# Convolution taps placed inside the GLU matmul loop, and attention scores issued in pairs

### Which function is being tuned?

```python
u = rms_norm(h, g_norm)
q, k, v, gate_a, cu, gate_c = split(u @ w_in)            # 2048 -> 7168
a = softmax(s[:, 0]) - lam * softmax(s[:, 1])            # two score maps of 64 dimensions per head
o_att = rms_norm(a @ v, g_subln) * (1 - lam_init) * silu(gate_a)
ca, cb = split(cu)
g = ca * sigmoid(cb)                                     # GLU, 1024 channels
c = causal_dwconv(concat([conv_hist, g]), w_dw) + b_dw   # 31 taps per channel
o_conv = (silu(layer_norm(c, g_cln, b_cln)) @ w_pw) * silu(gate_c)
h = h + concat([o_att, o_conv]) @ w_out
h = h + sigmoid(rms_norm(h, g_ple) @ w_pg) * (p_l @ w_ple)
```

### Which lines change?

Attention: the loop issues `stage_a` for two blocks (m=0 and m=1 of one key block) and then `stage_b` for the two blocks of the pair before. Convolution: the decode history is loaded, transposed, multiplied and summed (30 taps) before the GLU loop; the taps of a channel group, with the decode tokens' last tap, come inside the GLU loop directly behind that group's GLU output, and ScalarE writes them to `cT`. The squares and the sums for the layer norm come after the loop, and the squares are taken from `cT`.

```diff
                 n_it = len(its)
-                for ix in range(n_it + LA):
-                    if ix < n_it:
-                        stage_a(ix)
-                    if ix - LA >= 0:
-                        stage_b(ix - LA)
+                for p_ in range(n_it // 2 + 1):
+                    if 2 * p_ < n_it:
+                        stage_a(2 * p_)
+                        stage_a(2 * p_ + 1)
+                    if p_ >= 1:
+                        stage_b(2 * (p_ - 1))
+                        stage_b(2 * (p_ - 1) + 1)
...
             gate_mult(3072, oT)
 
+            for b in range(NS):
+                S.dma("sp", lambda e, b=b: e.dma_start(out=sct[:], in_=state_conv[b, :, :]), writes=["sct"])
+                pi = next_ps()
+                pv = ps[pi][:, 0:240].rearrange("p (c k) -> p c k", k=30)
+                S.group("pe", [lambda e, oc=oc, pv=pv: e.transpose(pv[:, oc, :], sct[:, oc * 128:(oc + 1) * 128],
+                                                                    identf[0:30, 0:30]) for oc in range(8)],
+                        reads=["sct", "identf"], writes=[PK(pi)])
+                S.op("act", lambda e, b=b, pv=pv: e.activation(out=histT[:, :, b, 0:30], in_=pv, func=AF.Copy),
+                     writes=[PK(pi), "histT"])
+            S.op("dve", lambda e: e.tensor_tensor(out=histT[:, :, :, 0:30], in0=histT[:, :, :, 0:30],
+                                                  in1=wdw[:, :, 0:30].unsqueeze(2).to_broadcast([128, 8, 8, 30]), op=ALU.mult),
+                 reads=["wdw"], writes=["histT"])
+            S.op("dve", lambda e: e.tensor_reduce(out=csum[:], in_=histT[:, :, :, 0:30], axis=AX.X, op=ALU.add),
+                 reads=["histT"], writes=["csum"])
+
+            st_chunks = [(0, 512), (512, 512), (1024, NS)]
+
+            def conv_taps(oc):
+                a = acc[oc % 2]
+                ak = ("acc", oc % 2)
+                S.op("dve", lambda e: e.tensor_scalar(
+                    out=a[:, 0:S_OWN], in0=gT[:, oc, 2:2 + S_OWN], scalar1=wdw[:, oc, 0:1], scalar2=vecs[:, 0, oc:oc + 1],
+                    op0=ALU.mult, op1=ALU.add), reads=[("gT", oc), "wdw", "vecs"], writes=[ak])
+                for k in range(1, 31):
+                    S.op("dve", lambda e, k=k: e.scalar_tensor_tensor(
+                        out=a[:, 0:S_OWN], in0=gT[:, oc, 2 + k:2 + k + S_OWN], scalar=wdw[:, oc, k:k + 1],
+                        in1=a[:, 0:S_OWN], op0=ALU.mult, op1=ALU.add), reads=[("gT", oc), "wdw"], writes=[ak])
+                S.op("dve", lambda e: e.scalar_tensor_tensor(
+                    out=a[:, S_OWN:NTOK], in0=gT[:, oc, 32 + S_OWN:32 + S_OWN + NS], scalar=wdw[:, oc, 30:31],
+                    in1=csum[:, oc, :], op0=ALU.mult, op1=ALU.add), reads=[("gT", oc), "csum", "wdw"], writes=[ak])
+                S.op("dve", lambda e: e.tensor_scalar(
+                    out=a[:, S_OWN:NTOK], in0=a[:, S_OWN:NTOK], scalar1=vecs[:, 0, oc:oc + 1], scalar2=None, op0=ALU.add),
+                    reads=["vecs"], writes=[ak])
+                S.op("act", lambda e: e.activation(out=cT[:, oc, :], in_=a[:, :], func=AF.Copy),
+                     reads=[ak], writes=[("cT", oc)])
+
             glu_chunks = [(0, 512), (512, 512), (1024, 32 + NTOK - 1024)]
...
                         S.op("dve", lambda e, pa_=pa_, i=i, N=N, oc=oc, u0=u0: e.tensor_tensor(
                             out=gT[:, oc, u0:u0 + N], in0=ps[pa_][:, 0:N], in1=tmpf[i][:, 0:N], op=ALU.mult),
                             reads=[("tmpf", i)], writes=[PK(pa_), ("gT", oc)])
+                    conv_taps(oc)
...
-            for b in range(NS):
-                S.dma("sp", lambda e, b=b: e.dma_start(out=sct[:], in_=state_conv[b, :, :]), writes=["sct"])
-                pi = next_ps()
-                pv = ps[pi][:, 0:240].rearrange("p (c k) -> p c k", k=30)
-                S.group("pe", [lambda e, oc=oc, pv=pv: e.transpose(pv[:, oc, :], sct[:, oc * 128:(oc + 1) * 128],
-                                                                    identf[0:30, 0:30]) for oc in range(8)],
-                        reads=["sct", "identf"], writes=[PK(pi)])
-                S.op("act", lambda e, b=b, pv=pv: e.activation(out=histT[:, :, b, 0:30], in_=pv, func=AF.Copy),
-                     writes=[PK(pi), "histT"])
-            S.op("dve", lambda e: e.tensor_copy(out=histT[:, :, :, 30], in_=gT[:, :, 32 + S_OWN:32 + S_OWN + NS]),
-                 reads=[("gT", oc) for oc in range(8)], writes=["histT"])
-            S.op("dve", lambda e: e.tensor_tensor(out=histT[:], in0=histT[:],
-                                                  in1=wdw[:].unsqueeze(2).to_broadcast([128, 8, 8, 31]), op=ALU.mult),
-                 reads=["wdw"], writes=["histT"])
-            S.op("dve", lambda e: e.tensor_reduce(out=csum[:], in_=histT[:], axis=AX.X, op=ALU.add),
-                 reads=["histT"], writes=["csum"])
-
             ps_s1 = [next_ps(), next_ps(), next_ps()]
             ps_s2 = [next_ps(), next_ps(), next_ps()]
-            st_chunks = [(0, 512), (512, 512), (1024, NS)]
-            POOL_CH = {}
-            order = [6, 7, 0, 1, 2, 3, 4, 5]
-
-            def conv_taps(oc):
-                eng = "pool" if oc in POOL_CH else "dve"
-                a = POOL_CH.get(oc, acc[oc % 2])
-                ak = ("accp", oc) if oc in POOL_CH else ("acc", oc % 2)
-                S.op(eng, lambda e: e.tensor_scalar(
-                    out=a[:, 0:S_OWN], in0=gT[:, oc, 2:2 + S_OWN], scalar1=wdw[:, oc, 0:1], scalar2=vecs[:, 0, oc:oc + 1],
-                    op0=ALU.mult, op1=ALU.add), reads=[("gT", oc), "wdw", "vecs"], writes=[ak])
-                for k in range(1, 31):
-                    S.op(eng, lambda e, k=k: e.scalar_tensor_tensor(
-                        out=a[:, 0:S_OWN], in0=gT[:, oc, 2 + k:2 + k + S_OWN], scalar=wdw[:, oc, k:k + 1],
-                        in1=a[:, 0:S_OWN], op0=ALU.mult, op1=ALU.add), reads=[("gT", oc), "wdw"], writes=[ak])
-                S.op(eng, lambda e: e.tensor_scalar(
-                    out=a[:, S_OWN:NTOK], in0=csum[:, oc, :], scalar1=vecs[:, 0, oc:oc + 1], scalar2=None, op0=ALU.add),
-                    reads=["csum", "vecs"], writes=[ak])
-
-            def conv_follow(oc, first, last):
-                a = POOL_CH.get(oc, acc[oc % 2])
-                ak = ("accp", oc) if oc in POOL_CH else ("acc", oc % 2)
+            for oc in range(8):
                 i = oc % 2
-                S.op("act", lambda e: e.activation(out=cT[:, oc, :], in_=a[:, :], func=AF.Copy),
-                     reads=[ak], writes=[("cT", oc)])
-                S.op("act", lambda e: e.activation(out=sqb[i][:, :], in_=a[:, :], func=AF.Square),
-                     reads=[ak], writes=[("sqb", i)])
+                S.op("act", lambda e, oc=oc, i=i: e.activation(out=sqb[i][:, :], in_=cT[:, oc, :], func=AF.Square),
+                     reads=[("cT", oc)], writes=[("sqb", i)])
                 for ci, (t0, N) in enumerate(st_chunks):
                     S.group("pe", [
-                        lambda e, ci=ci, t0=t0, N=N: e.matmul(ps[ps_s1[ci]][:, 0:N], onesb[:], cT[:, oc, t0:t0 + N],
-                                                              start=first, stop=last),
-                        lambda e, ci=ci, t0=t0, N=N: e.matmul(ps[ps_s2[ci]][:, 0:N], onesb[:], sqb[i][:, t0:t0 + N],
-                                                              start=first, stop=last)],
+                        lambda e, ci=ci, t0=t0, N=N, oc=oc: e.matmul(ps[ps_s1[ci]][:, 0:N], onesb[:], cT[:, oc, t0:t0 + N],
+                                                                     start=(oc == 0), stop=(oc == 7)),
+                        lambda e, ci=ci, t0=t0, N=N, oc=oc, i=i: e.matmul(ps[ps_s2[ci]][:, 0:N], onesb[:], sqb[i][:, t0:t0 + N],
+                                                                          start=(oc == 0), stop=(oc == 7))],
                         reads=[("cT", oc), ("sqb", i), "onesb"], writes=[PK(ps_s1[ci]), PK(ps_s2[ci])])
-
-            for oc in range(8):
-                conv_taps(oc)
-                conv_follow(oc, first=(oc == 0), last=(oc == 7))
             for ci, (t0, N) in enumerate(st_chunks):
                 S.op("act", lambda e, ci=ci, t0=t0, N=N: e.activation(out=mu[:, t0:t0 + N], in_=ps[ps_s1[ci]][:, 0:N],
                                                                      func=AF.Copy, scale=1.0 / 1024),
```

### What does the profiler show before the change?

One profiled execution on the slowest core, in us unless ns is written; L12 is line 12 of the kernel. 1 busy time (PEld: TensorE's weight loads), 2 busy tenths in 40 slices (PEclk: granted clock), 3 DMA queues, 4 the chain that ended last, 5 costly groups with the idle time before them and its releaser, 6 DMA issues.

```text
span 3278.9 us, 23398 instructions; the slowest of 8 cores (3250.6 to 3278.9 us)
## 1 busy us (share of the span) xinstructions
PE 1585.3 (48%) x7140; PEld 666.1 (20%) x7140; DVE 1319.1 (40%) x1471; ACT 689.8 (21%) x1034; POOL 482.9 (15%) x510
## 2 busy tenths in 40 slices
PE   1773997676676664000024435864000047785570
PEld 0332442111111110000013332322000013333230
DVE  1212223445445545788830001001999940123122
ACT  2424433343344332000000001100000031014014
POOL 0000002343343332122212210000000000000000
PEclk9995996555555555555555557986555568896785
DMA  6252350000000000444456664233000004530312
GB/s 135 65 82 86 68 117 23 0 1 0 0 0 0 0 0 23 173 191 187 194 123 110 113 116 65 39 52 77 0 0 0 0 0 107 101 58 9 58 29 116
DMA packets 83143, 206.82 MB, mean 63 GB/s; under 512 B 5089, under 2 KB 61034, under 8 KB 74661
## 3 DMA queue, kind: packets, MB, share of 16 engines
q0 software_dynamic: 70048, 158.34, 23.0%
q1 hardware_dynamic: 12973, 46.98, 4.0%
HBM read 279.47 MB, written 18.02 MB: 91 GB/s over the span
## 4 chain that ended last, share of the span: by engine, by line
PE 39%; DVE 22%; DMA 22%; issue 7%; ACT 6%; POOL 3%; DVEq 0%; POOLq 0%; ACTq 0%; SPq 0%
PE ps L359 17%; DVE acc L786 9%; DMA vc<-cache_v,idx 6%; DMA kc<-cache_k,idx 5%; PE ps L483 4%; PE ps L463 4%; PE ps L699 4%; DVE kc L593 2%; DVE sS L596 2%; DMA wb<-w_in 2%; PE ps L727 2%; POOL xa L491 2%; PE ps L620 2%; PE ps L498 2%; DVE of L516 2%
## 5 line engine op out<-in xcount | busy, mean ns | idle before, releaser
L359 PE MATMUL ps<-wb,uT 128*128 128x512 bf16 (+1 forms) x1952 | 448.1, 387 | 53.4 <-DMA wb<-w_pg 53.4
L786 DVE SCALAR_TENSOR_TENSOR acc<-gT,wdw,acc 128x1024 f32<-128x1024 bf16 x240 | 308.2, 1284 | 25.4 <-DVE acc L786 0.5
L483 PE MATMUL ps<-pT,vb 128*128 128x512 bf16 x448 | 248.5, 555 | 93.7 <-ACT pT L468 61.7
L491 POOL TENSOR_TENSOR xa<-xa,pT 128x512 f32<-128x512 f32 (+3 forms) x208 | 217.2, 1044 | 335.3 <-ACT pT L468 332.8
L491 DVE TENSOR_TENSOR xa<-xa,pT 128x512 f32<-128x512 f32 (+3 forms) x208 | 148.3, 713 | 255.1 <-ACT pT L468 132.6
L463 PE MATMUL ps<-qT,kT 64*128 64x512 bf16 x448 | 248.8, 557 | 0.0
L359 PEld LDWEIGHTS ps<-wb,uT 128*128 128x128 bf16 (+1 forms) x1952 | 189.2, 99 | 285.1 <-issue 74.4
L620 PE MATMUL ps<-vc,pS 128*2 128x128 bf16 x1024 | 119.1, 309 | 175.6 <-DMA vc<-cache_v,idx 175.6
L292 POOL DMA_DIRECT2D wb<-w_in x36 | 32.3, 897 | 1103.7 <-PE ps L839 436.6
L468 ACT ACTIVATE pT<-ps,cbias 128x512 bf16<-128x512 f32 x256 | 167.2, 686 | 117.4 <-DVE xa L488 47.2
L803 PE MATMUL ps<-cT,onesb 128*128 128x512 bf16 (+1 forms) x24 | 11.4, 477 | 336.5 <-ACT sqb L799 336.5
(11 more groups left out here) (171 smaller groups left out, 1916.8 us busy)
## 6 DMA issues: line engine op xcount, KB each, us to landing
wb<-w_in POOLq DMA_DIRECT2D x36, 1024.0 KB, 9.1
xa<-x_ctx SPq DMA_DIRECT2D x8, 1024.0 KB
xa<-x_own SPq DMA_DIRECT2D x8, 1024.0 KB
hb<-x_own SPq DMA_DIRECT2D x8, 1024.0 KB
wb<-w_out POOLq DMA_DIRECT2D x8, 1024.0 KB, 8.6
wb<-w_pg POOLq DMA_DIRECT2D x8, 1024.0 KB, 8.4
o_y<-xa SPq DMA_DIRECT2D x8, 1024.0 KB
o_k<-qf SPq DMA_DIRECT2D x16, 256.0 KB
```

Source lines behind the costliest of these rows:

```text
L359: fns.append(lambda e, c=c: e.matmul(ps[pi][0:n, 0:ncols], lhs_fn(c), wbuf[:, c, :], start=(c == 0), stop=(c == nk - 1)))
L483: lambda e: e.matmul(ps[4 + m][:, off:512], vb[:, kb, h * 128:(h + 1) * 128], pT[sb_i][:, 0:N], start=(kb == 0), stop=(kb == nkb - 1))],
L491: S.op(ae, lambda e: e.tensor_tensor(out=lacc[m][:, off:512], in0=lacc[m][:, off:512], in1=pT[sb_i][:, 0:N], op=ALU.add), reads=[("pT", sb ...
L786: S.op(eng, lambda e, k=k: e.scalar_tensor_tensor(out=a[:, 0:S_OWN], in0=gT[:, oc, 2 + k:2 + k + S_OWN], scalar=wdw[:, oc, k:k + 1], in1=a ...
```

### How fast was the old version?

| what | value |
|---|---|
| time, median of 3 runs | 3286.74 us (3281.72 to 3288.05) |
| the profiled execution's own time | 3279.97 us |
| its span on the slowest core | 3278.9 us |
| TensorE (PE) busy | 1585.3 us, 48% |
| VectorE (DVE) busy | 1319.1 us, 40% |
| ScalarE (ACT) busy | 689.8 us, 21% |
| GpSimd (POOL) busy | 482.9 us, 15% |
| L491 POOL, row sum of m=0 | 208 instructions, mean 1044 ns |
| L472 POOL, mask of a diagonal block | 128 instructions, median 426 ns |

### What was expected?

VectorE was to bound the convolution stage and TensorE to set attention's pace off the diagonal. 3287 us less 111 us (convolution) and 85 us (attention) gave about 3090 us, range 3035 to 3165 us.

### Faster or slower?

Faster: a run takes 5.8% less time than it did.

| what | before | after |
|---|---|---|
| time, median of 10 runs each | 3285.25 us | 3094.57 us (3089.6 to 3105.1) |
| ratio, 95% interval | | 0.9417 (0.9393 to 0.9441) |
| the profiled execution's own time | 3279.97 us | 3093.64 us |
| its span on the slowest core | 3278.9 us | 3092.6 us |
| TensorE / VectorE busy | 1585.3 / 1319.1 us | 1424.5 / 1409.4 us |

A forecast was written before the change was run, and what follows sets the result against it.

The forecast's parts named there:

- 111 us from the convolution stage: Convolution stage: GLU matmuls of the next channel group run under this group's taps; 453 us against 564 us, a gain of 111 us.
- 85 us from attention: Attention off the diagonal: a pair's two score matmuls overlap, 1.62 us in place of 2.16 us over 160 pairs, about 85 us.
- VectorE then bounds the stage at 47 us a group: Convolution stage: 43 us of taps, three GLU products and 2 us of waiting make about 47 us a group, 375 us for eight.
- 2 us had been put down: Convolution groups: ScalarE waits for the taps, copies them and makes the next sigmoid, estimated as 2 us more a group.
- The first group's GLU: Convolution stage: one group's GLU stands ahead of the eight groups, 170/8 = 21 us.
- squares and sums behind the loop: Convolution stage: the squares and sums left behind the loop cost 12 us.
- the history ahead of the GLU loop: Convolution stage: the history stands ahead of the groups and also covers the first weight load, 45 us.
- 1.62 us a pair: Attention off the diagonal: with the two score matmuls overlapping, a pair of blocks takes 1.62 us, down from 2.16 us.
- the count: Attention: all 160 pairs off the diagonal gain from the overlap, about 85 us.
- diagonal pairs keep their time: Attention: the 64 diagonal pairs are held by GpSimd's masks and sums and keep their time.
- The feared way to a slower kernel: GLU exposed (147 us), no score overlap, masks ahead of sums on diagonal pairs (26 us): about 3350 us; slower given 0.03.

### Why was the prediction right?

The forecast was 3090 us, by 111 us from the convolution stage and 85 us from attention; 3094.57 us was measured. The main cause of the gain is that TensorE's GLU matmuls now run under VectorE's convolution taps. With the taps put in a loop of their own behind the GLU loop, and all else as changed, the kernel took 3201.91 us, 107 us more, and the convolution stage was 110 us longer (641.4 us against 531.6 us).

- **The convolution stage, forecast 111 us, traces 132 us.** The step "VectorE then bounds the stage at 47 us a group" held: the groups' first taps lie between 2064.9 and 2394.0 us, seven groups apart, which is 47.0 us each. In each of these turns VectorE waited 1.74 us for the sigmoid that stands behind ScalarE's copy of the taps; 2 us had been put down. The first group's GLU took 18.8 us (21 forecast), and squares and sums behind the loop added 12 us (51 us from the last tap to the next stage, 39 us before), as forecast.
- **The mis-sized term is the history ahead of the GLU loop:** 45 us forecast, 29.6 us measured. Before, it stood behind the GLU loop for 51 us. Ahead of the loop the first of its eight small loads was issued at 1935.0 us, long before TensorE reached the first transposes at 2016.4 us, so only seven round trips of about 4.2 us were left, and the first weight load ran under them. Before, TensorE also waited for the first of these loads (issued at 2242.3 us, first transposes at 2252.9 us), and VectorE's multiplication and sum of the history (2.23 and 2.22 us) stood ahead of the taps; now they run under the first group's GLU. The loads after:

```profile
L721 PE MATMUL ps<-identf,sct x64: 214/287/289, 2016.4 to 2045.9; 30*128 30x30 f32 x64
L718 SPq DMA_DIRECT2D sct<-state_conv x8: 323/323/323, 1935.0 to 2043.0; - x8
```

- **Attention, forecast 85 us, trace 61 us.** The mechanism held: the two maps' score matmuls use different halves of the array's rows and overlap. With both on one half (the second map's scores left out and the first map's made twice) the kernel took 3137.34 us, 43 us more, and a pair of blocks (one key block, both maps) took 1.93 us; with the change it takes 1.50 us, and before it took 2.16 us. The forecast of 1.62 us a pair left out that two like matmuls in a row start 0.43 us apart and not 0.54 us, so a pair gained more than forecast.
- **The steps of attention that failed are the count, and that diagonal pairs keep their time.** The forecast multiplied 0.54 us by all 160 pairs off the diagonal. Per half head (one head with one half of the queries), from GpSimd's first sum to its first mask, 15.62 us became 12.36 us with eight such pairs, and 24.25 us became 18.53 us with twelve: 3.3 and 5.7 us, or 72 us over eight heads. The first pairs of a half head wait for the epilogue of the half before, in both kernels (two sums, then over 3 us of idle time on GpSimd). On the diagonal, from the first mask to the next half head's first copy, 13.25 us became 13.98 us on average, some 11 us in all. 72 - 11 = 61 us. With the old alternation of scores and values put back on the diagonal alone, that stretch was 13.65 us on average and the kernel took 3091.84 us: the new order explains 5 of the 11 us, and where the rest of the diagonal's loss comes from stays open.
- **The feared way to a slower kernel did not come:** it was that TensorE would not get ahead of VectorE, and each group would expose its 21 us of GLU. TensorE did get ahead: under the taps it stood idle 143.5 us waiting for VectorE to free PSUM, not the other way round.
- **The two parts do not disturb each other:** the attention loop alone took 3222.25 us and the convolution part alone 3156.34 us, against 3285.18 us, so the gains of 63 and 129 us add up to the whole. The forecast's two errors, 21 us too little and 24 us too much, nearly cancel; that the total came within 5 us of the measured time is luck.

### What carries over to other kernels?

When two engines work in turn on independent channel groups, put the slow engine's work of a group behind the fast engine's work of the same group in program order. Then cost the stage as the slow engine's time plus whatever an in-order third engine holds back at each turn (here 1.74 us of a 47 us group). Two matmuls that contract over 64 partitions each are worth listing next to each other when one reads partitions 0 to 63 and the other 64 to 127; and when such a gain is multiplied out, count only the iterations that run at the steady pace.

### What did the runs show of the hardware that was not expected?

- The order alone is worth something on TensorE: with both score matmuls of a pair on the same half of the rows, where the two take 1.03 us and not 0.61 us, like matmuls started 0.43 us apart and unlike ones 0.54 us apart, at the 1.2 GHz level (granted clock 0.50). A pair took 1.93 us in this order and 2.16 us in turn.
- A faster clock gave nothing back in the pairs that were looked at. The granted clock in attention rose from 0.52 to 0.63 on average. In the stretch shown it is 0.51 from 566 to 570.5 us (the 1.2 GHz level) and 1.00 from 571.2 to 579 us (the 2.4 GHz level), after TensorE had twice stood idle for ScalarE, 2.90 us up to 561.09 us and 2.78 us up to 566.11 us; value matmuls then take 0.38 us in place of 0.61 us. Yet a pair took 1.50 us at the lower level and takes 1.56 us at the higher one (VectorE's sums start at 573.30, 574.86 and 576.42 us). TensorE's value matmuls now wait for ScalarE's exponentials (0.20 and 0.28 us a pair), ScalarE waits for GpSimd's sums (0.30 us), and GpSimd's sums follow each other without a pause. The change, GpSimd and then VectorE, one sum of 512 columns a pair each:

```profile
571.29 5.97 POOL L491 TENSOR_TENSOR xa<-xa,pT 128x512 f32<-128x512 f32 x4 [0.28 <-ACT pT L468]
```

```profile
573.30 1.39 DVE L491 TENSOR_TENSOR xa<-xa,pT 128x512 f32<-128x512 f32 x1 [0.17 <-ACT pT L468]
574.86 1.39 DVE L491 TENSOR_TENSOR xa<-xa,pT 128x512 f32<-128x512 f32 x1 [0.17 <-ACT pT L468]
...
579.54 0.69 DVE L491 TENSOR_TENSOR xa<-xa,pT 128x512 f32<-128x512 f32 x1 [0.17 <-ACT pT L468]
```

  A GpSimd sum takes 1.42 us here (the one that starts at 574.29 us), 1.15 us where it runs apart; VectorE's takes 1.39 us beside it and 0.69 us alone. No run took one of them away, so that they hold each other up is read from these rows and not shown by an experiment. The Trainium skill, page "SBUF — State Buffer", section "Who interferes with whom", says that a VectorE instruction with two SBUF inputs contends with a GpSimd instruction that reads SBUF, and these rows agree. The same page of the Trainium skill, section "Summary: rules for kernel authors", says that in this case the second to issue blocks until the first finishes. By that the two sums would need 1.84 us a pair (1.15 + 0.69, an estimate); the rows show 1.56 us, less than that.
